# Attention steps: the second weight tile rounded and split in step 5, two bias pairs in other steps

**Profiler page.** One profiled execution on the slowest core, in us unless ns is written; L12 is line 12 of the kernel. 1 busy time (PEld: TensorE's weight loads), 2 busy tenths in 40 slices (PEclk: granted clock), 3 DMA queues, 4 the chain that ended last, 5 costly groups with the idle time before them and its releaser, 6 DMA issues.

```text
span 2668.7 us, 46216 instructions
## 1 busy us (share of the span) xinstructions
PE 2622.8 (98%) x18014; PEld 2593.3 (97%) x18014; DVE 2065.9 (77%) x3919; ACT 1059.1 (40%) x1866; POOL 0.2 (0%) x4
## 2 busy tenths in 40 slices
PE   8999999899999999999999999999999999999998
PEld 8999999899999999999999999998999999999997
DVE  7787986767756888798689878786776568988877
ACT  5145253533222534525352534535242225253453
POOL 0000000000000000000000000000000000000000
PEclk9999999999999999999999999999999999999998
DMA  7433422222333232242223243221413322324321
GB/s 279 138 110 110 160 95 95 92 86 96 123 126 112 78 111 95 93 160 95 95 95 119 87 153 111 98 96 60 145 61 130 126 79 95 119 87 153 105 101 59
DMA packets 77804, 295.38 MB, mean 111 GB/s; under 512 B 25168, under 2 KB 31568, under 8 KB 54096
## 3 DMA queue, kind: packets, MB, share of 16 engines
q1 hardware_dynamic: 51552, 211.16, 22.2%
q10 hardware_dynamic: 26096, 82.16, 8.9%
HBM read 289.62 MB, written 6.82 MB: 111 GB/s over the span
## 4 chain that ended last, share of the span: by engine, by line
PE 95%; DVE 3%; DMA 1%; ACT 1%; issue 1%; ACTq 0%; SPq 0%; DVEq 0%
PE psum L787 10%; PE psum L792 10%; PE psum L791 10%; PE psum L527 6%; PE psum L529 6%; PE psum L530 6%; PE psum L572 4%; PE psum L575 4%; PE psum L576 4%; PE psum L1053 3%; PE psum L1055 3%; PE psum L1056 3%; PE psum L676 2%; PE psum L680 2%; PE psum L681 2%; PE psum L888 2%
## 5 line engine op out<-in xcount | busy, mean ns | idle before, releaser
L792 PE MATMUL psum<-Th,w_lo 128*128 128x320 f32 x1024 | 316.4, 309 | 0.0
L787 PE MATMUL psum<-Th,w_hi 128*128 128x320 f32 x1024 | 316.3, 309 | 0.0
L791 PE MATMUL psum<-Tl,w_hi 128*128 128x320 f32 x1024 | 316.1, 309 | 0.0
L1114 ACT ACTIVATE w_hi<-w_raw 128x2048 fp32r<-128x2048 f32 x98 | 187.4, 1912 | 311.2 <-DVE acc L1675 157.0
L527 PE MATMUL psum<-Hh,w_hi 128*128 128x320 f32 x896 | 277.7, 310 | 2.8 <-DVE Hl L1979 2.4
L529 PE MATMUL psum<-Hl,w_hi 128*128 128x320 f32 x896 | 277.2, 309 | 0.0
L530 PE MATMUL psum<-Hh,w_lo 128*128 128x320 f32 x896 | 277.1, 309 | 0.0
L1592 DVE TENSOR_TENSOR w_lo<-w_raw,w_hi 128x2048 fp32r<-128x2048 f32 x98 | 224.2, 2288 | 53.5 <-ACT w_hi L1114 52.9
L787 PE MATMUL psum<-Uh,w_hi 128*128 128x320 f32 x768 | 237.5, 309 | 0.0
L791 PE MATMUL psum<-Ul,w_hi 128*128 128x320 f32 x768 | 237.2, 309 | 0.0
L792 PE MATMUL psum<-Uh,w_lo 128*128 128x320 f32 x768 | 236.6, 308 | 0.0
(11 more groups left out here) (326 smaller groups left out, 7253.4 us busy)
## 6 DMA issues: line engine op xcount, KB each, us to landing
w_raw<-in_wstream SPq DMA_DIRECT2D x184, 1024.0 KB, 4.8
ada_w<-in_ada ACTq DMA_DIRECT2D x145, 512.0 KB, 3.4
first_w<-in_ada SPq DMA_DIRECT2D x9, 512.0 KB, 14.8
first_w<-in_ada_first SPq DMA_DIRECT2D x6, 512.0 KB, 9.0
gath<-in_rpb SPq DMA_DIRECT2D x128, 24.0 KB, 3.5
G<-gath ACTq DMA_DIRECT2D x4, 768.0 KB, 4.6
X<-in_xT SPq DMA_DIRECT2D x8, 320.0 KB, 15.4
yT<-X SPq DMA_DIRECT2D x8, 192.0 KB, 1.9
```

The source lines that it names most:

```text
L787: m1 = pe.matmul(out, hi[:, k, :], rh, start=(start and k == 0), stop=False, skip_group_check=not start)
L791: pe.matmul(out, hi[:, k, :], rl, start=False, stop=False, skip_group_check=not start)
L792: mm = pe.matmul(out, lo[:, k, :], rh, start=False, stop=(k == 3), skip_group_check=not start)
L1114: act.activation(hi, w_raw[:, r, :, :], ACT.Copy).then_inc(s_whi, 1)
```

**Old kernel.**

| what | before |
|---|---|
| time, median of 3 runs (lowest to highest) | 2670.79 us (2670.07 to 2671.3) |
| time of the profiled execution / its span | 2670.52 us / 2668.7 us |
| granted PE clock over the span | 0.993 of full speed |
| PE busy | 2622.8 us, 98% |
| DVE busy | 2065.9 us, 77% |
| ACT busy | 1059.1 us, 40% |
| chain of waits, shares | PE 95%, DVE 3%, DMA 1%, ACT 1% |
| ACT rounding of a weight tile (L1114), mean | 1912 ns |
| DVE low part of a weight tile (L1592), mean | 2288 ns |
| load of a weight tile, issue to landing, median | 4.8 us |

**Reference program.**

```
s_win = einsum(q, k_band) + bias          # 8 grid rows x 16 columns round each latent query
s_win = where(col_ok, s_win, -1e30)
s     = concat([s_win, einsum(q, k_ctx)])  # and all 128 context keys
o     = softmax(s) @ [v_band | v_ctx]      # context queries: context keys alone
mix   = (sigmoid(gate_A) * fft2(f).real @ w_fourier + sigmoid(gate_B) * o @ w_na_out) @ w_out
```

**Modification.** In ACT's list the second of the two tiles that are rounded within a pass is rounded in step 5 in place of 6. In DVE's list its low part is made in step 5 in place of 7. Bias pair 3 is made in step 4 in place of 5, and pair 5 in step 6 in place of 7, where pair 4 also is. The wait for the attention's inputs in step 1 stands as it did.

```diff
-BIAS_STEP = {1: 0, 2: 1, 3: 2, 5: 3, 6: 4, 7: 5}
+BIAS_STEPS = {1: (0,), 2: (1,), 3: (2,), 4: (3,), 6: (4, 5)}
...
-                    if n in (1, 6):
+                    if n in (1, 5):
                         round_tile()
...
-                    if n in BIAS_STEP:
-                        if n == 1:
-                            dve.wait_ge(s_att, C["att"].next(64 if hh == 0 else 32))
-                        p, kind = divmod(BIAS_STEP[n], 3)
+                    if n == 1:
+                        dve.wait_ge(s_att, C["att"].next(64 if hh == 0 else 32))
+                    for step in BIAS_STEPS.get(n, ()):
+                        p, kind = divmod(step, 3)
                         for h in (2 * p, 2 * p + 1):
                             g = G[:, h, :, BIAS_OFF[kind]:BIAS_OFF[kind] + WCOLS].rearrange("p r t -> p t r")
-                            slot = 2 * (BIAS_STEP[n] % 2) + h % 2
+                            slot = 2 * (step % 2) + h % 2
...
-                            bias_at[BIAS_STEP[n]] = C["dve"].next()
+                            bias_at[step] = C["dve"].next()
...
-                    if n in (2, 7):
+                    if n in (2, 5):
                         low_tile()
```

**Estimate beforehand.** The prediction took PE, 98% busy, to bound the kernel. From waits of 6.2 us it took off four times (0.25 + 0.25) and some slips, giving about 4.8 us: 2670.8 - 4.8 = 2666.0 us, range 2663.8 to 2669.6.

**Effect.** About level: a run takes 0.26% less time than it did.

| what | before | after |
|---|---|---|
| time, median of 12 runs (lowest to highest) | 2669.62 us (2666.69 to 2671.3) | 2662.57 us (2661.26 to 2663.49) |
| ratio of the times | | 0.9974, 95% interval 0.9966 to 0.9982 |
| span of the profiled execution | 2668.7 us | 2659.6 us |
| granted PE clock over the span | 0.993 | 0.995 |
| PE / DVE / ACT busy | 2622.8 / 2065.9 / 1059.1 us | 2618.4 / 2066.4 / 1058.6 us |

The kernel is 7.05 us faster, 0.26%; by the interval of the ratio the gain lies between 4.8 and 9.1 us. The engines carry out the same instructions, and only the busy times of PE (4.4 us less) and of PEld, its weight load (4.6 us less), have moved by more than 1 us. With more runs than before the prediction, the median of the kernel before has itself come down from 2670.79 to 2669.62 us.

The account below looks back on a forecast made before the run.

Parts of the forecast that it names:

- the sum of that gain: Over the four attention passes: 6.2 us less four times (0.25 + 0.25), less some slips of order, about 4.8 us.
- the waits at 6.2 us: PE's waits for DVE in the four passes: 4.7 us for stored head outputs, 1.5 us for the row maximum.
- what comes back at 2.0 us: New PE waits charged against the gain: four times (0.25 + 0.25) us, in step 7 and at a later store.
- A change within 0.2%: Whole kernel: time within 0.2% of before, chance 0.58; faster by over 0.2% had 0.37.
- all three waits of a pass: Steps 7 and 8: store of 7, maximum and store of 8 no longer late without DVE's 3.4 us in step 7.
- a wait of 0.25 us in step 7: Store moves from 561.36 to about 563.3, so PE's product at 563.46 waits about 0.25 us per pass.
- an estimated 0.25 us at a later store: Each pass: PE meets DVE again at a later store, and an estimated 0.25 us comes back.
- The starting point: Time of the kernel before from which the forecast gain was subtracted: 2670.8 us.
- The way to slower: Step 5's rounding some 4 us late, stores behind hold PE: +11 us, 2682 us; slower by over 0.2%: chance 0.05.

**Why the prediction missed, point by point.**

The prediction was 2666.0 us with 2663.8 as its lower end; the kernel took 2662.57 us. The direction and the place were right, the size was too small: a gain of 4.8 us was forecast. The step that failed is the sum of that gain. It took the waits at 6.2 us (they were worth 6.9) and what comes back at 2.0 us (it was 1.1), and it had no term for PE's clock. A change within 0.2% was thought likelier than a larger one; the measured 0.26% has an interval of 0.18 to 0.34%.

**The main cause.** An attention pass is a pipeline of ten steps. In each, PE makes scores and head outputs, and DVE takes the maximum of the scores and stores the head outputs; later products of PE wait for both. Before the change DVE made a bias pair (1.09 us) and the low part of a weight tile (2.29 us) in step 7, and so the store of step 7, and the maximum and store of step 8, came after PE wanted them: in an ordinary pass PE waited 0.29, 0.36 and 0.80 us. The change takes pair and tile out of the step, and the three waits are gone. When 3.74 us of other DVE work were put back into that place alone, with tile and bias where the change has them, an attention pass took 44.7 us again in place of 42.8 (44.16 before), and the kernel 2673.58 us. Moving the tile alone, or the bias pairs alone, gave passes of 43.1 us and 2663.2 us: the two moves share one slack, either takes most of it.

**What the waits were worth: right in place, too small in size.** The prediction took 6.2 us from the list of PE's waits and said that all three waits of a pass would go; they went. By start times of PE's products the three intervals were 0.35, 0.41 and 0.87 us longer than they are now in an ordinary pass, 1.63 us, and 2.0 us in the first, 6.9 us in all. The list counts idle time from the end that the profile models for the product before, and a following product can start ahead of that end: products of 128x256 are shown 0.28 us long and start 0.12 us apart. This fits the difference of 0.05 to 0.07 us at each wait.

**What comes back: right in place, too large.** The tile moves to step 5 and the second bias pair to step 6, ahead of stores there. For the delay that this passes on, the prediction charged PE a wait of 0.25 us in step 7, and an estimated 0.25 us at a later store. The later one was 0.25 us. The one in step 7 was 0.05 us, 0.03 of it made good at once: the maximum of step 6 came 0.7 us later in place of 0.8, the second bias pair added 1.02 us in place of 1.15 (2.20 for two pairs against 1.18 for one); so the store came 1.74 us later and not 1.95, and PE's product followed it with that 0.05 us of delay. Both together cost 1.1 us over four passes, not 2.0.

**The sum was wrong on paper.** 6.2 less four times 0.5 is 4.2 us, not the 4.8 that the prediction went on with; the slip moved the forecast 0.6 us towards what was measured, which was luck. With the measured terms it is 6.9 - 1.1 = 5.8 us, and the passes say the same: 44.49 + 44.17 + 44.15 + 44.15 (the fourth without its drop) less 171.23 is 5.73 us.

**A term that was put at nothing, and whose size stays open: the clock.** The prediction held the waits to cost only their own length. In the fourth pass before, PE's products ran at 0.41 us in place of 0.28 for some 3 us behind the waits, and the pass took 1.5 us longer than the others. Two traces of the kernel before have this drop at the same place, and so has the kernel with the DVE work put back (3.0 us longer); the kernel after and the two kernels with one of the two moves alone, in which PE waits 0.5 us at most in a pass, don't. With the drop the passes of the two traces differ by 7.23 us. That the shorter waits keep the clock up is argued from these single traces and not shown, since a drop can also come and go between executions whatever the kernel: one in the opening, which no kernel changes, stands in four of the six traces. Both traced executions of the kernel before, 2670.52 and 2671.05 us, lie near the upper end of its times (2665.95 to 2671.37). The measured 7.05 us exceed the 5.73 by 1.3 us; against the median of 31 later executions of the kernel before, 2668.29 us, beside which the kernel after was not run again, the gain would be 5.7 us, and nothing would be left over. So the runs allow the clock anything from nothing to 1.5 us of the gain.

**The starting point.** The three runs that the prediction started from had a median of 2670.79 us; twelve runs gave 2669.62. These 1.2 us are part of the miss in the absolute time and none of the gain. From 2670.8 us the terms as measured would have given 2665.0 us, inside the range of 2663.8 to 2669.6; that the time came out below it is owed to the starting point and to the 1.3 us that stay open.

**The way to slower** (the weight tile not landed when ACT is to round it in step 5, so that DVE's work behind it comes late) didn't come: in the first pass ACT began to round at 553.07, as its copies ended, and DVE's wait for it, 2.16 us, ends ahead of anything that PE needs.

**What to carry to other kernels.**

In a software pipeline find, step by step, which engine ends the step; a helper engine with 77% busy time over all can still hold the main engine in the two steps in which the main engine's own work is short, and work moved from there into a step in which the helper idles is a gain though nothing gets less. Several moves out of one step share its slack (here 1.05 us each alone, 1.36 together), so don't add up their single gains. Price a wait by start-to-start intervals against a step without the wait, not by the list of waits alone. And before a difference between two traces is put down to a change, compare the granted clock of both, stretch by stretch, also where nothing was changed.

**What the runs showed of the hardware.**

Waits of under 1 us each were followed by a drop of PE's granted clock. In the fourth pass of the kernel before PE waited 0.28, 0.37 and 0.80 us within some 5 us; the third wait ended at 1973.16, and from about 1974.5 us on the clock was down, and products of 128x256 took 0.41 us in place of 0.28. The granted clocks of 0.95 and 0.71 in the two stretches of 5 us round it say half clock for 3.4 us (5 x 0.05 / 0.5 + 5 x 0.29 / 0.5), full before and after. Step 9's transposes show it (before, PE's timeline):

```profile
1973.16 1.61 PE L888 MATMUL psum<-V,PT 128*128 128x64 f32 x12 [0.80 <-DVE Otok L2226]
1974.56 1.49 PE L898 MATMUL psum<-ident,pr 128*128 128x128 f32 x6
...
1976.28 0.41 PE L468 MATMUL psum<-cst_h,Fl 128*128 128x256 f32 x1
```

Six transposes took 1.49 us where the second pass needs 0.83. With longer waits (the DVE work put back) a stretch of 5 us stood at 0.50 throughout, the lower of the two levels (1.2 GHz). The Trainium skill, page "TensorE: Matmul & The Clock Gate", section "What's actually happening", says that the gate is set by how busy PE has lately been and passes either half or all of the clock's pulses; this trace agrees, with 0.50 in that stretch; in the passes without a drop it stands at 1.00. Why it falls in the fourth pass alone, with the same waits in all four, is open.

A drop can come in one execution and not in another though PE ran the same instructions ahead of it, with the same wait. In the opening, which no kernel here changes, PE waits 2.4 us for DVE near 124 us in all six traces. Behind this wait the clock fell in four of them (both of the kernel before, the tile alone, the DVE work put back) and stayed full in two (the kernel after, the bias pairs alone). PE's wait and the stretch behind it, before:

```profile
124.82 0.63 PE L527 MATMUL psum<-Hh,w_hi 128*128 128x320 f32 x1 [2.38 <-DVE Hl L1979]
124.00:130.00 6.00, 5.18 (x26) 5.18 (x27) 5.86 (x10) 1.16 (x1) 0.00 (x0) 0.72 0.28 94
```

and after:

```profile
123.84 0.42 PE L527 MATMUL psum<-Hh,w_hi 128*128 128x320 f32 x1 [2.37 <-DVE Hl L1979]
124.00:130.00 6.00, 6.00 (x42) 6.00 (x43) 5.90 (x8) 0.18 (x1) 0.00 (x0) 1.00 0.33 102
```

The whole opening took between 532.7 and 536.0 us in the six traces, nearly half of the measured gain: 535.0 to 536.0 us in the four with this drop, 532.7 and 534.1 in the two without. So compare a stretch with itself rather than two spans. The kernel with the tile alone has the drop in the opening and none in the fourth pass; so the two don't always come together.
